# Splitting three weight groups in parts or later, copying the Fox gates out earlier, and loading the decay rows in two sets

## The diff under test

At the entrance of MLA one weight group is split in three parts of 512, 512 and 1024 columns where it was split in two halves, and PE waits for the second part on its own. At the entrance of Fox, ScalarE takes the next group's high part behind both query tiles' squares and copies where it stood between the first tile's and the second's, and VectorE copies the gate columns (flT) ahead of that group's low part where it stood behind it and behind the head sums. The decay rows are loaded for heads 0 to 3 and for heads 4 to 15, each set with a semaphore, where all came at once. In the third block the group of step 31 is split in two halves on both engines where it was split whole.

```diff
--- before.py
+++ after.py
@@ -137,6 +137,7 @@
 FOX_CHUNKS = [0, 2, 4, 1, 3, 5]
 FOX_AT = {(7, 0): 0, (8, 0): 1, (8, 1): 2, (10, 0): 3, (10, 1): 4, (12, 0): 5, (12, 1): 6}
 FOX_REST = 7
+DECAY_HEADS = (0, 4)
 FOX_BLOCKS = ((0, 0), (1, 1), (1, 0))
 FOX_SPLITS = (8, 10, 12, 16)
 
@@ -374,7 +375,7 @@
         forget_exp = sem("forget_exp")
         forget_in = sem("forget_in")
         decay_out = sem("decay_out")
-        decay_in = sem("decay_in")
+        decay_in = [sem(f"decay_in{n}") for n in range(2)]
         fox_exp = sem("fox_exp")
         lane_ready = [sem(f"lane_ready{i}") for i in range(2)]
         pl_done = sem("pl_done")
@@ -1037,6 +1038,8 @@
             open_acc(q + 1)
             def between(t, k):
 
+                if (t, k) == (0, 1):
+                    pe.wait_ge(lo_half, 2)
                 if (t, k) == (0, 2):
                     wait_group(g + 2)
 
@@ -1117,7 +1120,7 @@
                 def gate_wait(t, k):
 
                     if (t, k) == (0, 4):
-                        pe.wait_ge(lo_half, 2 if name == "p0" else 3)
+                        pe.wait_ge(lo_half, 3 if name == "p0" else 4)
                     if (t, k) == (0, 5):
                         wait_group(g + 2)
                     if t == 0 and k == DK - 2:
@@ -1553,16 +1556,17 @@
                     split(g)
                 done[0] = max(done[0], min(n, NGROUPS))
 
-            def split_halves():
-
+            def split_parts(*ends):
 
                 g = done[0]
                 s = g % RING
                 act.wait_ge(raw_in[s], raw_at(g))
                 act.wait_ge(w_used, g - RING + 1)
-                for n in range(2):
-                    w = slice(n * GC // 2, (n + 1) * GC // 2)
-                    act.activation(wh[:, s, w], raw[:, s, w], ACT.Copy).then_inc((hi_half, hi_done)[n], 1)
+                a = 0
+                for e in ends:
+                    act.activation(wh[:, s, a:e], raw[:, s, a:e], ACT.Copy)\
+                       .then_inc(hi_done if e == GC else hi_half, 1)
+                    a = e
                 done[0] += 1
 
             def squares(r, t):
@@ -1607,7 +1611,7 @@
                         continue
 
                     if r == 1 and t:
-                        split_halves()
+                        split_parts(512, 1024, GC)
                         squares(r, 0)
                         split_to(done[0] + 1)
                         squares(r, 1)
@@ -1914,8 +1918,6 @@
                     for half in range(2):
                         attend((w + k, half))
                 for t in range(NT):
-                    if n == 0 and t:
-                        split_to(g + 5)
                     tile_ready(act, fill, t, g + w + 1)
                     if c < 4:
                         m = n - n // 3
@@ -1931,6 +1933,8 @@
 
                             act.wait_ge(acc_read[q % 2], acc_reads(q - 2))
                         act.activation(qf[:, t, 0:512], acc(q, t), ACT.Copy).then_inc(acc_read[q % 2], 1)
+                        if t:
+                            split_to(g + 5)
             for n in range(FOX_REST, 2 * PAIRS + 4):
                 (odd if n % 2 else even)(n // 2)
                 if n in FOX_SPLITS:
@@ -1984,6 +1988,8 @@
                 fill = q + B2_FILL[c]
                 for k in range(2):
                     w = 2 * c + k
+                    if w == 31:
+                        split_parts(GC // 2, GC)
                     split_to(g + w + 3)
                     silus_first = k == 1 and what == "a_gate"
                     if not silus_first:
@@ -2125,6 +2131,21 @@
                        .then_inc((lo_half, lo_done)[n], 1)
                 done[0] += 1
 
+            def split_parts(first, *ends):
+
+                g = done[0]
+                s = g % RING
+                a = 0
+                for n, e in enumerate(ends):
+                    if e == GC:
+                        dve.wait_ge(hi_done, g - 1)
+                    else:
+                        dve.wait_ge(hi_half, first + n)
+                    dve.tensor_tensor(wl[:, s, a:e], raw[:, s, a:e], wh[:, s, a:e].bitcast(F32), ALU.subtract)\
+                       .then_inc(lo_done if e == GC else lo_half, 1)
+                    a = e
+                done[0] += 1
+
             def rest_x(name, r, t, k, n):
 
                 dve.wait_ge(xh_done, NT * DK * r + n + 1)
@@ -2212,8 +2233,7 @@
                             residual(q, g, scale, 1)
                         rest_x(name, r, 0, k, k)
                     rest(name, r, 1)
-                    dve.wait_ge(hi_half, 1)
-                    split_halves()
+                    split_parts(1, 512, 1024, GC)
                     return
                 for t in range(NT):
                     residual(q, g, scale, t)
@@ -2639,8 +2659,8 @@
                 if i < PAIRS:
                     if i >= 2:
                         dve.wait_ge(m_ready[3], hf[3] + i - 1)
-                    if i == 0:
-                        dve.wait_ge(decay_in, 16 * NT)
+                    if 2 * i in DECAY_HEADS:
+                        dve.wait_ge(decay_in[DECAY_HEADS.index(2 * i)], 16 * NT)
                     for lane in range(2):
                         head = 2 * i + lane
                         dve.wait_ge(m_ready[lane], hf[lane] + 2 * i + 2)
@@ -2665,10 +2685,10 @@
                     n = FOX_AT[at]
                     (odd if n % 2 else even)(n // 2)
 
+            dve.wait_ge(w_used, g + 3)
+            dve.tensor_copy(flT[:, :], acc(q + 1, 0)[0:2 * H, 0:S]).then_inc(acc_read[(q + 1) % 2], NT)
             split_to(g + 5)
             sum_heads(0)
-            dve.wait_ge(w_used, g + 3)
-            dve.tensor_copy(flT[:, :], acc(q + 1, 0)[0:2 * H, 0:S]).then_inc(acc_read[(q + 1) % 2], NT)
             scale_heads(0)
             dve.wait_ge(m_ready[3], f[3] + 1)
             for t in range(NT):
@@ -2819,6 +2839,8 @@
                 fill = q + B2_FILL[c]
                 for k in range(2):
                     w = 2 * c + k
+                    if w == 31:
+                        split_parts(3, GC // 2, GC)
                     split_to(g + w + 3)
                     if w == 1:
                         dve.wait_ge(m_ready[3], hf[3] - 1)
@@ -3000,9 +3022,11 @@
                     pool.wait_ge(m_read[3], HEADS["fox"][1][3])
                     pool.dma_start(decay_d[:, :, :], crows[:, :]).then_inc(decay_out, 16)
                     pool.wait_ge(decay_out, 16)
-                    for n in range(NT):
-                        pool.dma_start(decay[:, n, :, :], bass.AP(decay_d, (1 - n) * H * P, [[0, P], [1, H * P]]))\
-                            .then_inc(decay_in, 16)
+                    for m, (a, b) in enumerate(zip(DECAY_HEADS, (*DECAY_HEADS[1:], H))):
+                        for n in range(NT):
+                            pool.dma_start(decay[:, n, a:b, :],
+                                           bass.AP(decay_d, ((1 - n) * H + a) * P, [[0, P], [1, (b - a) * P]]))\
+                                .then_inc(decay_in[m], 16)
             pool.wait_ge(m_ready[3], PLAN["n6"][2][3])
             pool.wait_ge(pl_done, 1)
             pool.dma_start(p_f[:, :, :], I["p_by_feature"][1].rearrange("(k p) n -> p k n", p=P)).then_inc(p_in, 16)
```

## The program it belongs to

```python
def fox_mixer(hn, w_in, b_f, g_qn, g_kn, w_o):
    z = hn @ w_in
    q, k, v = ...                                   # 16 heads of 64
    f_logit = z[..., 3 * hd:] + b_f                 # 16 gate columns
    decay = jnp.cumsum(jax.nn.log_sigmoid(f_logit), axis=1)
    q = rms_norm(q, g_qn)
    k = rms_norm(k, g_kn)
    o = block_causal_attention(q, k, v, decay)      # logit += decay[t] - decay[s]
    return o.reshape(b, s, hd) @ w_o

for i in range(2):
    h = h + 0.5 * swiglu(rms_norm(h, g_ffn1[i]), ffn1_w_in[i], ffn1_w_out[i])
    h = h + (mla_mixer if i == 0 else fox_mixer)(rms_norm(h, g_mix[i]), ...)
    h = h + 0.5 * swiglu(rms_norm(h, g_ffn2[i]), ffn2_w_in[i], ffn2_w_out[i])
    h = h + sigmoid(rms_norm(h, g_ple[i]) @ ple_w_gate[i]) * (p[i] @ ple_w_proj[i])
```

## The kernel as it stood

| what | before |
|---|---|
| median of 3 runs | 1304.11 us (1302.74 to 1304.68) |
| profiled execution, its own time | 1302.51 us |
| span of that execution | 1300.7 us |
| PE busy | 1283.2 us, 99% |
| DVE busy | 929.7 us, 71% |
| ACT busy | 679.3 us, 52% |
| POOL busy | 125.9 us, 10% |
| granted TensorE clock | 0.999 of full speed |
| chain that ended last, by engine | PE 91%, DVE 4%, ACT 3%, issue 1% |

### Profiler output for the unedited kernel

How to read it: one execution, slowest core, us unless ns; L and a number is a source line. 1 busy time by engine, 2 the same in 40 slices (tenths; PEclk the granted TensorE clock), 3 DMA queues, 4 the chain that set the end, 5 groups by cost and what they waited for, 6 DMA issues and landing times.

```text
span 1300.7 us, 16758 instructions
## 1 busy us (share of the span) xinstructions
PE 1283.2 (99%) x6242; PEld 1057.4 (81%) x6242; DVE 929.7 (71%) x1298; ACT 679.3 (52%) x976; POOL 125.9 (10%) x190
## 2 busy tenths in 40 slices
PE   9999999999999999999999999999999999999997
PEld 6888888888888888888887777888888887788886
DVE  6878948986678956677875677667895656655674
ACT  7444537755444546544445567644444735566542
POOL 1000003711000000000001230000000133200000
PEclk9999999999999999999999999999999999999999
DMA  9665645228565655666564643466564496445541
GB/s 311 216 201 189 210 140 203 66 82 263 191 194 194 202 186 162 195 194 194 194 196 158 231 162 119 149 194 194 194 226 154 170 293 215 156 137 179 174 149 33
DMA packets 149505, 236.29 MB, mean 182 GB/s; under 512 B 10080, under 2 KB 104464, under 8 KB 148928
## 3 DMA queue, kind: packets, MB, share of 16 engines
q1 hardware_dynamic: 144432, 222.26, 52.6%
q0 software_dynamic: 4640, 12.81, 3.3%
q10 hardware_dynamic: 368, 0.37, 0.1%
HBM read 233.27 MB, written 4.47 MB: 183 GB/s over the span
## 4 chain that ended last, share of the span: by engine, by line
PE 91%; DVE 4%; ACT 3%; issue 1%; POOL 0%; DMA 0%; POOLq 0%; SPq 0%; ACTq 0%; DVEq 0%
PE acc L628 20%; PE acc L630 20%; PE acc L629 20%; PE acc L661 7%; PE acc L662 7%; PE acc L665 7%; PE misc L704 4%; DVE wl L2086 1%; ACT wh L1538 1%; PE misc L1339 1%; PE misc L888 1%; PE misc L1195 1%; ACT xh L1584 0%; PE acc L868 0%; ACT hn L1570 0%
## 5 line engine op out<-in xcount | busy, mean ns | idle before, releaser
L2086 DVE TENSOR_TENSOR wl<-raw,wh 128x2048 fp32r<-128x2048 f32 x199 | 450.6, 2270 | 183.5 <-ACT wh L1538 182.8
L1538 ACT ACTIVATE wh<-raw 128x2048 fp32r<-128x2048 f32 x205 | 383.5, 1894 | 125.3 <-PE acc L665 104.2
L628 PE MATMUL acc<-wh,xh 128*128 128x512 f32 (+1 forms) x832 | 324.5, 390 | 3.3 <-DVE xl L2132 1.6
L630 PE MATMUL acc<-wh,xl 128*128 128x512 f32 (+1 forms) x832 | 322.5, 388 | 0.0
L629 PE MATMUL acc<-wl,xh 128*128 128x512 f32 (+1 forms) x832 | 322.3, 387 | 0.0
L628 PEld LDWEIGHTS acc<-wh,xh 128*128 128x128 f32 x832 | 156.2, 188 | 36.7 <-DVE wl L2074 1.8
L630 PEld LDWEIGHTS acc<-wh,xl 128*128 128x128 f32 x832 | 156.2, 188 | 32.2
L629 PEld LDWEIGHTS acc<-wl,xh 128*128 128x128 f32 x832 | 156.2, 188 | 31.1
L1633 ACT ACTIVATE sg<-acc,rstd 128x256 f32<-128x256 f32 x88 | 41.4, 475 | 240.4 <-PE acc L630 240.3
L2252 DVE STREAM_TRANSPOSE aT<-a_n 32x384 f32<-32x384 f32 (+1 forms) x256 | 137.1, 536 | 3.9
L661 PE MATMUL acc<-wh,ah 128*128 128x512 f32 x320 | 124.8, 390 | 0.0
(11 more groups left out here) (365 smaller groups left out, 1613.1 us busy)
## 6 DMA issues: line engine op xcount, KB each, us to landing
raw<-in_ffn_w_in_dram SPq DMA_DIRECT2D x170, 512.0 KB, 4.8
raw<-in_ffn_w_out_dram SPq DMA_DIRECT2D x88, 512.0 KB, 4.3
raw<-in_w_in_dram SPq DMA_DIRECT2D x64, 512.0 KB, 4.7
raw<-in_fox_w_in_dram SPq DMA_DIRECT2D x24, 512.0 KB, 4.2
raw<-in_ple_w_gate_dram SPq DMA_DIRECT2D x16, 512.0 KB, 4.4
raw<-in_mla_w_o_dram SPq DMA_DIRECT2D x8, 512.0 KB, 4.0
raw<-in_fox_w_o_dram SPq DMA_DIRECT2D x8, 512.0 KB, 4.4
raw<-in_w_out_dram SPq DMA_DIRECT2D x8, 512.0 KB, 4.4
```

Source lines behind the costliest of these rows:

```text
L628: pe.matmul(dst, hi, rhs_h, start=first, stop=False)
L630: return pe.matmul(dst, lo, rhs_h, start=False, stop=last)
L1538: act.activation(wh[:, s, 0:n], raw[:, s, 0:n], ACT.Copy).then_inc(hi_done, 1)
L2086: dve.tensor_tensor(wl[:, s, 0:n], raw[:, s, 0:n], wh[:, s, 0:n].bitcast(F32), ALU.subtract)\
```

## Expected

TensorE, 99% busy, was taken to bound the kernel; -0.6 + 1.2 - 0.4 gave +0.2 us against a median of 1304.11 us. It named 1304.0 us, range 1302.0 to 1305.6, with chance 0.83 of the same time.

## On the chip

New time over old: 1.0016, so close to no change.

The changed kernel takes 1305.36 us (median of 22 runs, 1303.35 to 1309.05), the kernel before 1302.94 us over 22 runs. The ratio is 1.0016, with a 95% interval of 1.0009 to 1.0023: slower by about 0.16%, or 2.1 us (the two medians lie 2.4 us apart), where 1304.0 us against 1304.11 us, hardly any movement, was forecast.

A forecast was written before the change was run, and what follows sets the result against it.

The forecast's parts named there:

- PE sets the pace, and only its idle time can be won: Whole kernel: TensorE, 99% busy, bounds it, so the change can win only PE's small idle gaps beside the edits.
- The slip at Fox: Entrance of Fox: high part starts about 1.25 us later, the gates' chain slips, PE leaves about 1.2 us later.
- The earlier gate copy: Entrance of Fox: copying the gate columns earlier on VectorE spares a little more; no size given.
- The gain of 0.6 us at the entrance of MLA: Entrance of MLA: a smaller first part is ready roughly 1 us earlier, closing PE's 0.48 us gap; with restart 0.6 us.
- The gain of 0.4 us in the third block: Third block: PE's 0.26 us gap closes, winning about 0.4 us with the pipeline's restart.
- The decay rows: Fox: they cost VectorE 4.13 us of waiting, but PE shows no wait from it, so nothing is won.
- The strongest way to slower: Slip holds, delays the gates' later transpose and cumulative sums, later waits swallow both gains: about 1306 us; chance of slower 0.05.
- a chain that does not slip: Fox: should the gates' chain not slip, all gaps together give about 3 us; chance of faster 0.12.

## Review

### Why the prediction was wrong

The main cause: putting the high part of one weight group behind both query tiles' squares and copies on ScalarE delays the gates' chain, so that PE, which saves 1.05 us at the query copy, then waits 2.56 us before the gate matmuls. That edit alone, made on the kernel before, took 1.0015 of its time (1.0006 to 1.0024). With both edits of the order at Fox put back, and all else of the change kept, the ratio was 0.9998 (0.9989 to 1.0006). With that edit alone put back and the early gate copy kept, it was 1.0009 (1.0000 to 1.0018), which by itself settles nothing. The whole change took 1.0016 (1.0009 to 1.0023).

The prediction had this cause in its sum: 0.6 us won at MLA, 1.2 us lost at Fox, 0.4 us won in the third block, +0.2 us on balance. Two of its steps failed: it kept the gain at MLA, which was given back (0.65 us won, 0.73 us lost again), and it left out the clock, which by an estimate given below cost about 1.1 us. It also named 1304.0 us, 0.1 us below the median that it started from, where its own sum lay 0.2 us above.

**PE sets the pace, and only its idle time can be won: right for what is won.** PE is busy 99% of the span in both traces, and its instructions are the same, so each edit moved it by what its waits lost or gained. For what is lost it was incomplete, as the clock shows.

**The slip at Fox, forecast as 1.2 us lost: right in place, mechanism and size.** Against PE's start at the entrance, the high part comes 1.24 us later (1.25 us was forecast). In the timeline after, the low part that needs it starts at 713.65 us behind a wait of 0.61 us for ScalarE, and the head sums stand behind that, at 715.86 us. Between the entrance and the gate matmuls PE lost 1.22 us in the changed kernel (1.18 us won, 2.40 us lost), and 1.23 us with the edit alone. Reading off which queue the delayed instruction stands in, and which chain starts behind it, was enough for that. The earlier gate copy, which was to spare a little more, spared nothing: with it PE lost 1.22 us, without it 1.23 us.

**The gain of 0.6 us at the entrance of MLA: right at its place, wrong in the sum; a step that failed.** The first low part came in time and PE went on 0.65 us sooner. Some 12 us later, by the latent products, 0.61 us were given back, with a new wait of 0.30 us there, and 0.12 us more went soon after. The latents need the norm, whose squares stand on ScalarE behind the three parts of the group. ScalarE started those parts no earlier than before, and they take it 2.09 us where the two halves took 2.00 us. GpSimd's step of the norm took 1.25 us, as in the kernel before, and ended at 204.41 us, next to a low part of VectorE that ended at 204.36 us, and ScalarE waited 1.34 us for the norm. None of that started earlier because PE did. A gain counts only if the next point where PE meets another chain has slack; the sum took it without looking there. Had it done so, it would have come to about +0.8 us, near what a trace of the changed kernel without low clock shows against the trace of before: 0.84 us lost from 30 us on.

**The gain of 0.4 us in the third block: right.** PE won 0.6 us there and kept it; 0.16 us were lost again behind its last matmul, where another part of the change may be at work. **The decay rows, forecast as nothing: right**, since VectorE now waits 4.00 us for score matmuls where it waited 4.13 us for the rows.

**The clock was left out: the other step that failed.** The 0.84 us are 0.0006 of the time, where 1.0016 and 1.0013 were measured. The prediction counted a wait as its length. In the profiled execution, 2.56 us of idle time were followed by a stretch of 3.5 us with a granted clock of 0.54, most of it at 1.2 GHz, which cost another 1.19 us. This does not come every time: another trace with the same wait kept the full clock, and so did two of other variants with waits of 2.1 and 2.24 us. On average it shows. Nine matmuls without use, in place of the idle time, left the gate matmuls where they were (2.28 us lost up to them against 2.29 us) and took the time from 1305.31 to 1303.53 us on the same chip, with a ratio to before of 1.0004 (0.9995 to 1.0013), while the mean granted clock of its executions rose from 0.9972 to 0.9983. With the ScalarE edit alone, which makes a wait of 2.24 us, the clock fell from 0.9977 to 0.9966. The Trainium skill, "TensorE: Matmul & The Clock Gate", Part 1, says that the throttled clock is the default and that activity releases it, and lists two states of that gate, 1.2 and 2.4 GHz; the 0.54 behind the wait and the 1.00 around it fit.

What is not settled is the exact share. The mean clock was 0.9968 over 33 executions of the changed kernel and 0.9977 over 56 of the kernel before; 0.0009 of 1303 us is an estimate of 1.1 us, and with the 0.84 us it makes 1.9 us, where the mean times of all executions on record (1305.6 us over 33 and 1303.8 us over 78) lie 1.8 us apart. Filling the idle time gave 1.4 us in the mean and 1.8 us in the median, part of which can be luck in the first 30 us, where no edit acts and three of the eight traces have a low clock. A dozen executions are few for such means: with both orders at Fox put back, and so without the long wait, the clock was 0.9973. The other low stretch of that profiled execution, after 253 us, cost 1.50 us. It stands where no edit acts and is missing in every other trace, so it is not counted to the wait at Fox. But 8 of the 33 executions have the same low clock of 0.994 and 1307.5 us or more, and none of the 56 has; whether the change makes such a stretch likelier, no run shows.

**The ways named to slower and to faster.** The strongest way to slower, the slip holding and the other gains swallowed by later waits, came about in part: the gain at MLA went, the one in the third block stayed. What brought the loss up to that size was the clock, which it did not name. For a chain that does not slip the prediction gave about 3 us won; its own terms, 0.6, 1 and 0.4 us, add up to 2.0 us.

**The start of the range.** It was set around the median of three runs of the kernel before, 1304.11 us. Over 22 runs that kernel has 1302.94 us, so that 1304.0 us, forecast as hardly any change, was in fact 1.1 us above it. That 1305.36 us lies inside the range of 1302.0 to 1305.6 us is luck of this start: the same range set 1.2 us lower would have missed it.

### What to carry to other kernels

Moving an instruction later in an engine's queue delays all that stands behind it there; before taking the gain at the wait that it removes, follow the first result behind it to the next point where the busiest engine waits for it. A wait of TensorE can cost more than its length: the one of 2.56 us here was followed in one of two traces by half the clock for some 3.5 us, and matmuls without use in its place brought the time from 1305.31 to 1303.53 us. A gain in the middle of a kernel is to be checked at the next meeting of chains, not at its own line.

### What the runs showed of the hardware

A tiny instruction of GpSimd (128 x 8) took 2.67 us where it takes 0.27 us elsewhere, beside a VectorE subtraction with both inputs in SBUF that had 2.27 us to run; it ended 0.06 us after that one. At the entrance of MLA the same shows on a smaller scale: 1.25 us for an instruction of 0.19 us, ended 0.05 us after the subtraction beside it. The Trainium skill, "SBUF — State Buffer", section "Who interferes with whom", says that a VectorE instruction with two SBUF inputs contends with a GpSimd instruction that reads SBUF; the trace agrees, with these numbers. By the recorded starts the GpSimd instruction of 2.67 us began 0.34 us before the subtraction, the one at MLA 1.09 us after it began; both lasted until it was through. This is why moving the head sums ahead of the low part shortened PE's wait for the gates only from 2.6 to 2.1 us, and why a queue's order has to be read together with what runs beside it.
